# Context slabs from slab 6 on, prompt rows transferred first, one PSUM bank for own panels

## The edit

Context slabs lie at 6, 9, 14, 19, 24, 29, 34 instead of 12, 17, 20, 23, 28, 31, 34; from 34 on the order is the one of before. The band panel `dk1` moves from slab 8 to 10 and `dv1` from 13 to 15; the own panel `dk2` begins at slab 25 instead of 24. The prompt rows are asked for ahead of slab 0 instead of after it. All own panels up to the gates use PSUM bank 0 (before, the first used bank 1). The squares of the prompt rows are summed half by half in one buffer, which no longer lies in the buffers of the high parts, so the split of the first context slabs no longer waits for the sums. Key transposes of the paged cache start at slab 12 instead of 11. The remaining edits are waits that go with the new order.

```diff
--- before.py
+++ after.py
@@ -124,8 +124,8 @@
 LATE = ([("y", j) for j in range(4)] + [("out", j) for j in range(4)]
         + [(x, j) for j in range(FB // 4) for x in ("up_g", "up_u")] + [("down", j) for j in range(4)])
 BLOCKS = {"y": 12, "down": FB}
-MIX = {0: "LLLL", 1: "LLLLH", 2: "LLHLLH", 3: "LLHLHLH", 4: "LHLHLHLH"}
-HEAVY_SLABS = (0, 0, 1, 1, 2, 1, 2, 2, 2, 1, 0, 3, 3, 3, 3, 0, 0)
+MIX = {0: "LLLL", 1: "LLLLH", 2: "LLHLLH", 3: "LLHLHLH", 4: "LHLLHLH"}
+HEAVY_SLABS = (0, 2, 1, 1, 1, 1, 1, 2, 2, 1, 0, 3, 3, 3, 3, 0, 0)
 
 
 def order():
@@ -145,7 +145,7 @@
 PI = {panel: p for p, panel in enumerate(PANELS)}
 S_Y, S_OUT, S_UP, S_DOWN = BEGIN["y", 0], BEGIN["out", 0], BEGIN["up_g", 0], BEGIN["down", 0]
 BANK = {}
-BANK.update({panel: n == 0 for n, panel in enumerate(LIGHT)})
+BANK.update({panel: 0 for panel in LIGHT})
 BANK.update({panel: 1 for panel in HEAVY})
 BANK.update({panel: (n + 1) % 2 for n, panel in enumerate(LATE)})
 
@@ -261,7 +261,7 @@
             JOBS[e + 3].append(("hturn", j))
 
     keys = KEYS
-    fox_at = [11 + n * (keys - 10) // (NPG - 1) for n in range(NPG)]
+    fox_at = [12 + n * (keys - 11) // (NPG - 1) for n in range(NPG)]
     dil_at = list(range(keys + 8, keys + 8 + NU - NPG))
     for n, s in enumerate(fox_at + dil_at):
         JOBS[s].append(("kturn", n))
@@ -420,7 +420,7 @@
         d_s = sb("d_s", [P, DKEYS], F32, U0 + 16384)
         sq_own = sb("sq_own", [P, KT, N], F32, U0)
         rel1 = sb("rel1", [HG, sum(SEG[1])], F32, U0 + 8448)
-        sq_ctx = [sb(f"sq_ctx{n}", [P, KT // 2, XC], F32, at) for n, at in enumerate((HI0, U0))]
+        sq_ctx = sb("sq_ctx", [P, KT // 2, XC], F32, U0)
         rv_ctx = sb("rv_ctx", [P, 2, XC], F32, U0 + 16384)
         sums_ctx = sb("sums_ctx", [P, XC], F32, U0 + 18496)
         suffix = sb("suffix", [P, 2, HF, 2 * NPG], F32, U0 + 20608)
@@ -469,8 +469,8 @@
         low_ld, mask_ld, xc_ld = sem("low_ld"), sem("mask_ld"), sems("xc_ld", 2)
         late_ld, last_ld = sems("late_ld", 2), sems("last_ld", SK)
         sq_ok, ss_mm, root_ok, hown_ok, hcls_ok = [sem(x) for x in ("sq_ok", "ss_mm", "root_ok", "hown_ok", "hcls_ok")]
-        sqc_ok, sumc_ok, ssc_mm, rootc_ok, rsc_ok, hctx_hi_ok, hctx_ok = [sem(x) for x in (
-            "sqc_ok", "sumc_ok", "ssc_mm", "rootc_ok", "rsc_ok", "hctx_hi_ok", "hctx_ok")]
+        sqc_ok, tree_ok, sumc_ok, ssc_mm, rootc_ok, rsc_ok, hctx_hi_ok, hctx_ok = [sem(x) for x in (
+            "sqc_ok", "tree_ok", "sumc_ok", "ssc_mm", "rootc_ok", "rsc_ok", "hctx_hi_ok", "hctx_ok")]
         wf_h, wf_ok, zero_ok, idx_ok = sem("wf_h"), sem("wf_ok"), sem("zero_ok"), sem("idx_ok")
         full = {b: sem(f"full_{b}") for b in "AB"}
         free = {b: sem(f"free_{b}") for b in "ABS"}
@@ -651,11 +651,11 @@
                     at = D_BLOCKS * P + N * g
                     sp.dma_start(d_bias[rows, at:at + N], shifted(h * NREL + SEG0[g][2], [[N, DT], [1, N]])).then_inc(db_ld, 16)
 
+            for n, k in enumerate(HALVES):
+                sp.dma_start(x_ctx[:, k].rearrange("p k t -> p (k t)"), I["x_ctx"][:, k.start * XC:k.stop * XC]).then_inc(xc_ld[n], 16)
+
             to_store = {p: END[PANELS[p]] + (11 if p in CTX else 8) for p in KV}
             for s in range(SLABS):
-                if s == 1:
-                    for n, k in enumerate(HALVES):
-                        sp.dma_start(x_ctx[:, k].rearrange("p k t -> p (k t)"), I["x_ctx"][:, k.start * XC:k.stop * XC]).then_inc(xc_ld[n], 16)
                 if s == 5:
                     sp.dma_start(cst[:, C_LOW:C_UNEG], I["consts"][:, C_LOW:C_UNEG]).then_inc(low_ld, 16)
                 if s == 18:
@@ -979,6 +979,7 @@
                 if n == 0:
 
                     pe.wait_ge(rsc_ok, 1)
+                    pe.wait_ge(free["A"], ORD["A", ("turn", PI["fq", 1])] + 1)
                 take("S", score_batch(n))
                 if kind == "fox":
                     pe.wait_ge(free["A"], ORD["A", ("lfa", 0)] + 1)
@@ -1209,9 +1210,7 @@
                 k = RAW_SLOT[s]
                 for u in range(2):
                     h = 2 * NTH[s] + u
-                    if h < HI1:
-                        act.wait_ge(sumc_ok, 1)
-                    else:
+                    if h >= HI1:
                         act.wait_ge(half_done, 2 * CTX_SLABS[(h - HI1) // 2] + u + 1)
                     if u == 0:
                         act.wait_ge(raw_ld[k], 16 * RAW_USE[s][1])
@@ -1251,10 +1250,11 @@
                     act.wait_ge(xc_ld[n], 16)
                     for k in range(half.start, half.stop):
                         copy(h_ctx_hi[:, k, :], x_ctx[:, k, :], gcols[:, 0, k:k + 1]).then_inc(hctx_hi_ok, 1)
-                    if n == 1:
-
+                    if n == 0:
                         act.wait_ge(ss_mm, 1)
-                    act.activation(sq_ctx[n][:], x_ctx[:, half], ACT.Square).then_inc(sqc_ok, 1)
+                    else:
+                        act.wait_ge(tree_ok, 1)
+                    act.activation(sq_ctx[:], x_ctx[:, half], ACT.Square).then_inc(sqc_ok, 1)
                 act.wait_ge(wf_ld, 32)
                 copy(wf2[:, :, 0:8], wf[:]).then_inc(wf_h, 1)
 
@@ -1324,6 +1324,9 @@
                 kind, j = PANELS[p]
                 act.wait_ge(half_done, closed(p))
                 act.wait_ge(rel_st, 16 * NG)
+                if kind == "dk" and p > CTXK[0]:
+
+                    act.wait_ge(key_out, 16 * sum(q < p for q in CTXK))
                 copy(k_nat[:] if kind == "dk" else v23[0:OWN, :], ps[LO:LO + OWN, bank(p), :]).then_inc(wide_ok, 1)
 
             def value_rows(p):
@@ -1349,7 +1352,8 @@
                 act.wait_ge(full["A"], ORD["A", ("own", p)] + 1)
                 if p in CTXK:
 
-                    act.wait_ge(full["A"], ORD["A", ("wturn", PI["dk", 1])] + 1)
+                    if p > PI["dk", 1]:
+                        act.wait_ge(full["A"], ORD["A", ("wturn", PI["dk", 1])] + 1)
                     if p != CTXK[0]:
                         act.wait_ge(key_out, 16 * CTXK.index(p))
                     out = k_own[:]
@@ -1538,18 +1542,21 @@
             def prompt_rows():
                 dve.memset(lfx[:], 0.0)
                 dve.memset(suffix[:], 0.0)
+                a = sq_ctx
                 for n, half in enumerate(HALVES):
 
                     dve.wait_ge(sqc_ok, n + 1)
+                    if n == 0:
+                        for width in (4, 2):
+                            link(dve.tensor_tensor(a[:, 0:width], a[:, 0:width], a[:, width:2 * width], ALU.add))
+                        dve.tensor_tensor(sums_ctx[:], a[:, 0], a[:, 1], ALU.add).then_inc(tree_ok, 1)
                     for k in range(half.start, half.stop):
                         ins = dve.scalar_tensor_tensor(out=h_ctx_lo[:, k, :], in0=x_ctx[:, k, :], scalar=gcols[:, 0, k:k + 1],
                                                        in1=h_ctx_hi[:, k, :].bitcast(F32), op0=ALU.mult, op1=ALU.subtract)
                     ins.then_inc(hctx_ok, 1)
-                a, b = sq_ctx
-                link(dve.tensor_tensor(a[:], a[:], b[:], ALU.add))
-                for width in (4, 2):
+                for width in (4, 2, 1):
                     link(dve.tensor_tensor(a[:, 0:width], a[:, 0:width], a[:, width:2 * width], ALU.add))
-                dve.tensor_tensor(sums_ctx[:], a[:, 0], a[:, 1], ALU.add).then_inc(sumc_ok, 1)
+                dve.tensor_tensor(sums_ctx[:], sums_ctx[:], a[:, 0], ALU.add).then_inc(sumc_ok, 1)
 
             def prompt_scales():
                 dve.wait_ge(rootc_ok, 1)
```

## What the kernel has to compute

```python
def rmsnorm(x, g):
    return x * rsqrt(mean(x * x, -1) + RMS_EPS) * g

def layer(x):                       # prompt: 256 rows; sample: 8 sequences x 8 rows, 2048 past keys
    h = rmsnorm(x, norm_pre_mix)
    q_f, k_f, v_f, f_logit, q_d, k_d, v_d = split(h @ w_in)      # D_MODEL = 2048
    o_fox = forgetting_attention(q_f, k_f, v_f, log_sigmoid(f_logit + b_forget), paged cache)  # 8 heads
    o_dil = dilated_window_attention(q_d, k_d, v_d, rel_bias_table, windows)                   # 3 groups x 4 heads
    g_fox, g_dil = split(sigmoid(h @ w_gate + b_gate))
    m = (g_fox * (o_fox @ w_o_fox) + g_dil * (o_dil @ w_o_dil)) @ w_out
    x = x + rmsnorm(m, norm_post_mix)
    g, u = split(rmsnorm(x, norm_pre_ffn) @ w_gate_up)           # D_FF = 5632
    return x + rmsnorm((silu(g) * u) @ w_down, norm_post_ffn)
# also returned: the new keys, values and log forget gates, and the window caches moved on
```

## Baseline

| | before |
|---|---|
| median of 3 runs | 952.07 us (948.48 to 960.65) |
| profiled execution | 953.88 us |
| span of the slowest core | 952.1 us |
| TensorE matmul busy | 722.8 us (76%) |
| VectorE / ScalarE / GpSimd busy | 193.7 / 150.2 / 67.7 us |
| DMA | 306.27 MB, mean 322 GB/s |
| chain that ended last | DMA 62%, TensorE 32% |

### Profiler output for the unedited kernel

The page is one execution under the profiler, slowest core; times in us unless marked ns, Lnnn a source line. Parts: engine busy times, 40 slices in busy tenths (PEclk is TensorE's granted clock), DMA queues, the critical chain, the costliest instruction groups (busy, mean ns, idle before and its releaser), DMA issues.

```text
span 952.1 us, 14108 instructions; the slowest of 8 cores (944.1 to 952.1 us)
## 1 busy us (share of the span) xinstructions
PE 722.8 (76%) x6266; PEld 442.4 (46%) x6266; DVE 193.7 (20%) x323; ACT 150.2 (16%) x263; POOL 67.7 (7%) x90
## 2 busy tenths in 40 slices
PE   1799998989888999997577675766666666666565
PEld 0335676778646887773333342333333333333232
DVE  3741333233325133230010200000000000000001
ACT  2320212122313213211210210000000000000010
POOL 2020122001001111000310000000000000000000
PEclk9999999999988999999999899999999999999999
DMA  9999899999999999999999999999999999999994
GB/s 261 331 325 311 257 298 296 315 285 324 321 323 328 330 340 309 325 322 329 310 363 335 341 339 335 343 339 337 337 338 342 335 339 332 342 336 342 337 343 175
DMA packets 49011, 306.27 MB, mean 322 GB/s; under 512 B 6671, under 2 KB 7167, under 8 KB 16191
## 3 DMA queue, kind: packets, MB, share of 16 engines
q1 hardware_dynamic: 38644, 269.28, 84.9%
q0 software_dynamic: 7264, 24.61, 8.4%
q10 hardware_dynamic: 3042, 11.47, 3.5%
HBM read 297.39 MB, written 12.13 MB: 325 GB/s over the span
## 4 chain that ended last, share of the span: by engine, by line
DMA 62%; PE 32%; DVE 2%; ACT 1%; SPq 1%; issue 1%; DVEq 0%; ACTq 0%
DMA raw<-in_w 58%; PE ps L875 8%; PE ps L851 5%; PE ps L853 5%; PE ps L852 4%; PE ps L871 3%; DMA out_kv_own<-v_own 2%; DMA d_bias<-bias_rows 2%; PE ps L1069 1%; PE ps L968 1%; DVE lo L1517 1%; PE ps L972 1%; PE ps L991 1%; SPq L637 1%; ACT hi L1204 0%
## 5 line engine op out<-in xcount | busy, mean ns | idle before, releaser
L875 PE MATMUL ps<-raw,m_st 128*40 128x256 f32 x1664 | 204.0, 390 | 106.7 <-DMA raw<-in_w 102.1
L875 PEld LDWEIGHTS ps<-raw,m_st 128*40 128x40 f32 x1664 | 101.6, 118 | 205.3 <-DMA raw<-in_w 109.3
L875 PE MATMUL ps<-raw,h_own 128*40 128x256 f32 x960 | 123.0, 401 | 12.5 <-DMA raw<-in_w 7.9
L851 PE MATMUL ps<-h_ctx_hi,hi 128*128 128x264 f32 x384 | 114.7, 299 | 11.6 <-DVE lo L1517 8.0
L875 PE MATMUL ps<-raw,hid_st 128*40 128x256 f32 x704 | 84.8, 382 | 44.5 <-DMA raw<-in_w 44.3
L853 PE MATMUL ps<-h_ctx_hi,lo 128*128 128x264 f32 x384 | 111.9, 291 | 0.0
L852 PE MATMUL ps<-h_ctx_lo,hi 128*128 128x264 f32 x384 | 111.8, 291 | 0.0
L875 PEld LDWEIGHTS ps<-raw,h_own 128*40 128x40 f32 x960 | 56.3, 121 | 65.3 <-issue 16.4
L875 PEld LDWEIGHTS ps<-raw,hid_st 128*40 128x40 f32 x704 | 42.5, 116 | 88.1 <-DMA raw<-in_w 45.0
L851 PEld LDWEIGHTS ps<-h_ctx_hi,hi 128*128 128x128 f32 x384 | 75.3, 196 | 16.0 <-DVE lo L1517 9.5
L852 PEld LDWEIGHTS ps<-h_ctx_lo,hi 128*128 128x128 f32 x384 | 75.7, 197 | 0.0
(11 more groups left out here) (290 smaller groups left out, 508.4 us busy)
## 6 DMA issues: line engine op xcount, KB each, us to landing
raw<-in_w SPq DMA_DIRECT2D x251, 1024.0 KB, 32.4
kv<-in_win_k POOLq DMA_DIRECT2D x6, 512.0 KB, 12.4
kv<-in_win_v POOLq DMA_DIRECT2D x6, 512.0 KB, 10.6
out_win_k<-kv ACTq DMA_DIRECT2D x6, 448.0 KB
out_win_v<-kv ACTq DMA_DIRECT2D x6, 448.0 KB, 10.2
x_ctx<-in_x_ctx SPq DMA_DIRECT2D x2, 1056.0 KB, 15.1
out_win_k<-in_win_k ACTq DMA_DIRECT2D x4, 512.0 KB, 9.9
out_win_v<-in_win_v ACTq DMA_DIRECT2D x4, 512.0 KB, 9.9
```

What stands on the lines that cost most here:

```text
L851: mm(out, w_hi[:, i, c], h_ctx_hi[:, k, :], start=k == 0, stop=False)
L875: ins = mm(ps[LO * half:LO * half + N, b_, 0:HW], st[:, k, :], w[:, 2 * u + i, HW * half:HW * half + HW], start=k == k0, stop=k == k1 - 1)
```

## Forecast, written ahead of the run

Before slab 92 transfers and TensorE's waits alternate as limits; from 444 us transfers bound it. Some 8 us gained (4.2 plus 3 to 4), less 3 and 1, gives 4 us earlier: 948 us, range 939 to 957.

## Timing with the edit

The kernel needs nearly the same time, 0.48% more.

The changed kernel took 955.04 us (median of 20 runs, 952.26 to 965.92) against 950.97 us for the kernel before (20 runs, 946.93 to 965.52). The ratio is 1.0048 with a 95% interval of 1.0026 to 1.0069: slower by about 4.6 us (the medians are 4.1 us apart). Ratios and intervals here leave out the executions in a slow state, where one die ran longer at a lower granted clock or the time lay over 1.5% above the kernel's fastest, so they differ a little from ratios of the medians. The profiled execution took 956.42 us.

The account below looks back on a forecast made before the run.

Parts of the forecast that it names:

- The queue is throttled less in one place.: In 108 to 120 us, transfers at 221 instead of 338 GB/s lose 4.2 us, which the new order wins back.
- Half of the waits for the splits go, 3 to 4 us.: In 150 to 300 us TensorE waits 7.5 us for splits of context slabs; about half should go.
- The transposes wait some 3 us more for the bias copies.: Slab 6 is split before the bias copies, so the first query transposes, which waited 2.5 us, wait some 3 us more.
- The one bank costs under 1 us: At slab 4, one bank for own panels means waiting for the eviction of panel fq0, under 1 us.
- The transfer-bound half passes it on.: From 444 us on, transfers run at 338 GB/s and that half only moves as a block, passing on the 4 us.
- The prompt rows first gain nothing.: At the start, prompt rows and slab 0 are fetched before slab 1 in either order, so no gain by themselves.
- The way to the other side: Early split stalls TensorE by 6 us, early context slabs leave the ring full, nothing returns by slab 34: 957 us.

## Review

### Why the prediction was wrong

The prediction was 948 us, some 4 us faster. The change is slower: 955.04 against 950.97 us, ratio 1.0048 (1.0026 to 1.0069). The time lies in the range given (939 to 957 us) only because that range is wide; the direction was wrong.

**The main cause.** The cause is the new order. Context slabs put earlier keep TensorE longer on the slabs ahead of 15, the buffers of the ring of six are given back later, the transfers fall behind between 60 and 108 us, and the stages up to 444 us don't make it good. With the new places of the context slabs alone, put into the kernel before, the ratio is 1.0050 (1.0020 to 1.0080); with everything else of the change and the old places it is 1.0006 (0.9970 to 1.0042). By 120 us the eight cores have 34.8 MB instead of 36.3, which is 4.6 us at the 338 GB/s of the later stages. That sum fits better than it should: the order alone, against all else of the change on the same chip, is short by 0.9 MB, which is 2.6 us, and ends 5.0 us later on the cores with a mean granted clock of 0.96 or more. That the order is the cause is shown by those two runs; the way through the ring is read from the traces, and was tested in one point: with the bias rows and the loads of cached keys ahead of the context slab at 6, so that the cache loads start at 61.4 us as they did before the change, the ratio is still 1.0061 (1.0024 to 1.0098).

**"The queue is throttled less in one place."** This step failed. The prediction took the 4.2 us of transfer time that 108 to 120 us lost as won back. That place did improve on core 5 (221 to 321 GB/s), but the 48 us ahead of it fell from 305 to 263 GB/s. The prediction priced the hole that it saw and put the stretch where the new work goes at nothing. The hole was too dear as well: 221 GB/s was core 5, its neighbour core 4 moved 326 GB/s in the same 12 us, and the eight cores averaged 264, which is (338 - 264) / 338 x 12 = 2.6 us, and 300 after the change. Nor are the early context slabs spaced by five, as the prediction has it: 6 and 9 are three apart, so three of them (6, 9, 14) lie ahead of slab 15, where one (12) did. A context slab takes TensorE 6.1 us and an own one 1.9 us (in the changed kernel slab 6 ran from 47.1 to 53.2 us, slab 7 from 54.1 to 56.0), so slab 12, which needs the buffer of slab 6, is asked for at 53.2 instead of 47.4 us: slab 6 starts 2.9 us later than before, and takes 6.1 us instead of 3.2. Slab 18 is asked for at 79.2 instead of 75.2 us. That both orders hold seven context slabs up to slab 34 is true and doesn't help: a sum at slab 34 says what TensorE has done by then, and transfers that stood still before aren't in it.

**"Half of the waits for the splits go, 3 to 4 us."** They fell by more, from 7.5 to 2.9 us in 100 to 300 us of core 5, and brought nothing. TensorE now waits 5.1 us for a weight slab that had not come; the wait changed its name and kept its size (7.5 us before, 2.9 + 5.1 = 8.0 us after).

**"The transposes wait some 3 us more for the bias copies."** In the changed kernel that wait is 2.5 us as before, because slabs 4 and 5 come later themselves; with the first panel in bank 1 again it is 5.2 us, so the size was right and hidden. **"The one bank costs under 1 us"** was mis-sized: the wait is 3.7 us, since VectorE evicts the first panel only after the sums of the prompt rows. Neither makes the loss: with the bank put back the kernel is still slower than before (1.0108, 1.0033 to 1.0183), and the old places of the context slabs with the one bank show none (1.0006).

**"The transfer-bound half passes it on."** This held in the main, in the other direction. Both kernels move 318 GB/s in 120 to 444 us on core 5. In 444 to 900 us the eight cores average 338.6 GB/s before and 340.2 after, which gave 2.2 us back in the traced pair of executions (they are 2.4 us apart and not 4.6).

**"The prompt rows first gain nothing."** It held: slab 1 landed at 25.5 us (25.4 us before).

**The way to the other side** that the prediction named, early context slabs that stall TensorE and give 957 us, was close to what happened in time. It had a stall of TensorE of 6 us as its cause. The stall was there and was smaller: TensorE's waits in 24 to 100 us on core 5 grew from 9.0 to 11.6 us. It makes about half of the 5.8 us by which slab 12 is asked for late; the other half is the context work of slab 6 itself, and the loss comes through the transfers behind both.

What stays open: how exactly the loss divides among the early context slabs. In some executions a pair of neighbouring cores has a granted clock of about 0.94 and ends late, which blurs the ratios; the mean end of the cores at 0.96 or more is the steadier measure here. With the context slab of 12 moved to 6 alone, these end 6.5 us later than in the kernel before (ratio of the slowest cores 1.0127, a low pair in all six executions), with a wait of 3.6 us ahead of slab 9 that only this kernel has. With that slab at 12 and the others at 9 and 14, they end 2.1 us later (1.0050, 1.0006 to 1.0093); 60 to 84 us is whole there, and 84 to 120 us moves 9.4 MB where the old places with the rest of the change move 9.8 MB. The kernels with all of the new order end 3.9 to 5.7 us later by this measure. So about half of the loss or more goes with the slab at 6 and the rest with those at 9 and 14, but no run gives their prices free of that wait.

### What to carry to other kernels

When a long phase behind is bound by transfers, count bytes moved by its start, not the work done: a reordering that lets the transfers fall behind early is a loss, even if the engines do the same sum of work, unless a later stage has transfer time to spare. With a ring of few buffers, price a heavy item by when it gives its buffer back, and look at the stretch that it moves into as closely as at the one it leaves. Before you price a hole in the transfers of one core, look at the same window of the others. A wait that shrinks is a gain only if no other wait takes its place at the same instruction.

### What the runs showed of the hardware

The clock on a core isn't what bounds this kernel late. The window of core 2 in 444 to 920 us, and one of core 5 in 36 to 40 us, both of the changed kernel:

```profile
444.00:920.00 476.00, 337.68 (x2538) 165.51 (x2540) 42.28 (x78) 45.31 (x92) 11.33 (x9) 0.91 1.00 340
```

```profile
36.00:40.00 4.00, 4.00 (x17) 1.80 (x18) 0.00 (x0) 0.00 (x0) 1.97 (x2) 0.50 0.94 313
```

Core 2 had a mean granted clock of 0.91 in 444 to 920 us and core 5 of 0.98; TensorE was busy 337.7 and 317.2 us, and the transfers ran at 340 and 341 GB/s. The second row is slab 4 on core 5: TensorE had waited 3.7 us for the eviction of the first panel, the granted clock was 0.50, the lower of its two levels (1.2 GHz, half of 2.4), and the slab took 3.64 us, where an own slab at full clock takes 1.9 us. The Trainium skill (TensorE: Matmul & The Clock Gate, What's actually happening) says that TensorE is clocked at 1.2 GHz after it has idled; the trace agrees, with 3.64 against 1.9 us for slab 4 behind its wait of 3.7 us.

Neighbouring cores differ by more than the effect under study. With the context slab of 12 moved to 6, cores 2 and 3 took 971.8 and 973.2 us and the other six 957.6 to 963.0 us. The metric is the slowest core, so such a pair sets the time. The two had a mean granted clock of 0.947 and 0.937, the others 0.962 to 0.977. A core below 0.955 stands in all six executions behind the ratio of that kernel, in three of eleven of the kernel before beside it, and in one of twelve of the kernel with the new order alone. It stands in 17 of 20 of the changed kernel; the three without took 954.8 us on average against the median of 955.0 us, so it is not what makes the changed kernel slower. Why a pair falls behind, and whether the kernel has a part in it, was not tried.

Neighbours can also differ in one stretch without any difference in clock. In 108 to 120 us of the kernel before the even cores moved 284 to 340 GB/s and the odd ones 203 to 221, all eight at a granted clock of 1.00. The cause was not tried.

The same kernel, the one before, took 950.97 us beside the changed kernel and 960.94 us in later runs beside four of its variants (whether on the same chip is not on record); those variants move about 336 GB/s in 444 to 900 us instead of 339 to 340. The Trainium skill (HBM Reference, Specifications (TRN2)) has two cores share one memory, with about 358 GB/s for each when both stream; the 336 to 341 GB/s of these traces lie 5 to 6% below that.
